# A decoder layer's expert results: placed by one-hot products on the chip instead of scattered to DRAM

## The edit

The scatter to `y_dram`, its filling with zeros ahead of the stream, and the reading back of the choices are gone. ScalarE now writes the result, 64 rows to a group, into a `float32r` tile (the high part) and VectorE the difference to PSUM (the low part) into the other 64 partitions. VectorE builds a one-hot matrix of slots by tokens, TensorE multiplies it with high and low parts stacked, for three tiles of token rows, and VectorE adds each, times its gate, to `acc`. In item i of the loop the products for the result of expert i - 1 stand between the `w_up` chunks of expert i + 1; in the last item no chunk lies between them. Only the core of the diff is shown.

```diff
-            sp.wait_ge(xg_clear, 1)
-            for n in range(NT * TOPK // 128):
-                sp.dma_start(y_dram[n * 128:n * 128 + 128], xg).then_inc(slots_clear, 16)
...
+            def rows_out_to(i, m, at, many_slots):
                 def product(groups):
+                    for c in range(2):
                         for g in range(groups):
+                            last = mm(psum[0:MT[m], at + c, :], to_token[:, g, m * 128:m * 128 + MT[m]], y_split[:, g, c], g == 0, g == groups - 1)
+                    last.then_inc(out_full, 1)
...
             def item(i, begin, end):
                 here = is_many(i)
+                def between(groups):
+                    if groups:
+                        up_chunk(i + 1, 0, groups)
+                        up_chunk(i + 1, 1, groups)
+                    turn_second(i, here)
+                    if groups:
+                        up_chunk(i + 1, 2, groups)
+                        up_chunk(i + 1, 3, groups)
+                    pe.wait_ge(turned_read, i * 2 + 2)
+                    for m in range(3):
+                        if not begin:
+                            if m:
+                                pe.wait_ge(out_read, i * 3 - 3 + m)
+                            else:
+                                pe.wait_ge(low_ready, i)
+                            rows_out_to(i - 1, m, 6, before)
+                        if groups:
+                            up_chunk(i + 1, 4 + m, groups)
+                    if groups:
+                        up_chunk(i + 1, 7, groups)
...
-            def result_copy(i, stored, many_slots):
+            def result_high(i, many_slots):
                 def group(g):
-                    if g == 0:
-                        act.wait_ge(down_used, i * 4 + 4)
-                        act.wait_ge(y_sent, stored * 16 + 16)
-                    rows = slice(g * HALF, (g + 1) * HALF)
-                    SE.activation(y_rows[rows, 0:512], psum[0:HALF, 4 + g, :], ACT.Copy)
-                    return SE.activation(y_rows[rows, 512:D], psum[HALF:CAP, 4 + g, :], ACT.Copy)
+                    for c in range(2):
+                        rows = slice(c * HALF, (c + 1) * HALF)
+                        last = SE.activation(y_split[rows, g, c], psum[rows, 4 + g, :], ACT.Copy)
+                    return last
...
+            def low_rows(i, e, many_slots, first):
+                def group(g):
+                    VE.tensor_tensor(to_token[:, g], token_iota, slot_token[:, g, bass.ds(i, 1)].to_broadcast([128, NT]), ALU.is_equal)
+                    for c in range(2):
+                        rows, other = slice(c * HALF, (c + 1) * HALF), slice((1 - c) * HALF, (2 - c) * HALF)
+                        last = VE.tensor_tensor(y_split[other, g, c], psum[rows, 4 + g, :], y_split[rows, g, c], SUB)
+                    return last
...
+            def add_rows(i, m, at):
+                M = MT[m]
+                dve.wait_ge(out_full, i * 3 + m + 1)
+                a = acc[0:M, m].rearrange("p (c n) -> p c n", c=2)
+                return VE.scalar_tensor_tensor(out=a, in0=psum[0:M, at:at + 2, :], scalar=gate_now[0:M, m], in1=a, op0=MUL, op1=ADD)
+            def combine(i):
+                dve.wait_ge(low_ready, i + 1)
+                for m in range(3):
+                    add_rows(i, m, 6).then_inc(out_read, 1)
...
                 hidden_rows(i0, 0, is_many(i0))
-                with dve.Fori(1, NE) as e:
+                low_rows(i0, 0, is_many(i0), r == 0)
+                hidden_rows(i0 + 1, 1, is_many(i0 + 1))
+                combine(i0)
+                with dve.Fori(2, NE) as e:
+                    low_rows(i0 + e - 1, e - 1, is_many(i0 + e - 1), False)
                     hidden_rows(i0 + e, e, is_many(i0 + e))
+                    combine(i0 + e - 1)
...
-            def scatter(i):
-                pool.wait_ge(y_ready, i + 1)
-                pool.indirect_dma_start(out=y_dram, out_offset=bass.IndirectOffsetOnAxis(ap=slots[:, i, 1:2].bitcast(u32), axis=0),
-                                        in_=y_rows, in_offset=None, bounds_check=NT * TOPK - 1, oob_is_err=False).then_inc(y_sent, 16)
...
                 for e in range(1, NE):
                     pool.wait_ge(x_turned, i0 + e)
                     gather(i0 + e)
-                    if e >= 2:
-                        scatter(i0 + e - 2)
-                scatter(i0 + NE - 2)
```

More of the change, by code:

```diff
@@ L149, in build @@
     from concourse import mybir
-    f32, i32, u32 = mybir.dt.float32, mybir.dt.int32, mybir.dt.uint32
+    f32, f32r, i32, u32 = mybir.dt.float32, mybir.dt.float32r, mybir.dt.int32, mybir.dt.uint32
     ALU, ACT, AX = mybir.AluOpType, mybir.ActivationFunctionType, mybir.AxisListType.X
@@ L169, in build @@
         early_part = ctx.enter_context(nc.sbuf_tensor("early", [128, 8 * SLOT], f32))
-        y_part = ctx.enter_context(nc.sbuf_tensor("y_part", [128, YCOLS], f32))
-        arena = ctx.enter_context(nc.sbuf_tensor("arena", [128, SIZE], f32))
+        with nc.sbuf_tensor("y_part", [128, YCOLS], f32) as y_part, nc.sbuf_tensor("arena", [128, SIZE], f32) as arena:
+            pass
+        y_two = ctx.enter_context(nc.sbuf_tensor("y_two", [128, 2, 2, 512], f32r))
+        ctx.enter_context(nc.sbuf_tensor("between", [128, YCOLS - 2 * D + SIZE - 2 * NT], f32))
+        to_token = ctx.enter_context(nc.sbuf_tensor("to_token", [128, 2, NT], f32r))
         page_ids = ctx.enter_context(nc.sbuf_tensor("page_ids", [1, NB * NPG], i32))
@@ L177, in build @@
         slot_dram = nc.dram_tensor("slot_dram", [CAP * ROUNDS * NE, ENTRY], i32).ap()
-        y_dram = nc.dram_tensor("y_dram", [NT * TOPK, D], f32).ap()
         conv_w = ctx.enter_context(nc.sbuf_tensor("conv_w", [128, 2, CK + 1], f32))
@@ L305, in build @@
         sg = hu[:, D:2 * D]
-        assert ec.at <= SIZE
-        y_rows = y_part[:, 0:D]
+        assert ec.at <= SIZE - 2 * NT
+        y_split = y_two
         ple = [y_part[:, 0:D], y_part[:, D:2 * D], uu.rearrange("p a b -> p (a b)")]
-        sel = arena[:, C0 + LAY["lower"][0]:C0 + LAY["lower"][0] + 3 * 128].rearrange("p (m n) -> p m n", m=3)
+        kept = Cut(C0 + LAY["tabnew"][0], C0 + LAY["headmask"][0])
+        token_iota = kept.take(NT)
+        kept = Cut(C0 + LAY["lower"][0], C0 + LAY["iota"][0])
+        slot_token, gate_now = kept.take(2, NI), kept.take(3, 1)
         assert LAY["headsum"][0] + 128 == LAY["lower"][0] + 3 * 128 and LAY["tabwin"][0] + KT * CAP <= NCONST
         x_sb = split(arena[:, C0 + LAY["tabwin"][0]:C0 + LAY["tabwin"][0] + KT * CAP], (KT, CAP))
[L313 to L316, removed]
+        ln2 = split(early_slot(2), (2, D))
         gates_sb = act_sb.rearrange("p a b -> p (a b)")[0:3 * NE, 0:NT]
@@ L344, in build @@
         gates_ready = sem("gates_ready")
-        sel_ready, last_full, last_read, weighed = sem("sel_ready"), sem("last_full"), sem("last_read"), sem("weighed")
+        slots_here, low_ready, out_full, out_read = sem("slots_here"), sem("low_ready"), sem("out_full"), sem("out_read")
         wo_shifted = sem("wo_shifted")
@@ L348, in build @@
         y_stored, var_ready, std_ready = sem("y_stored"), sem("var_ready"), sem("std_ready")
-        y_ready, y_sent, y_here, y_out = sem("y_ready"), sem("y_sent"), many("y_here", 3 * TOPK), sem("y_out")
+        y_ready, y_out = sem("y_ready"), sem("y_out")
         rows_out, states_out, wincopy_out, conv_out = sem("rows_out"), sem("states_out"), sem("wincopy_out"), sem("conv_out")
@@ L491, in _ @@
                 load_down(0, c)
+            sp.dma_start(ln2, A["ln"][:, 2:4]).then_inc(ln2_in, 16)
             def next_up(i, e):
@@ L517, in stream @@
                 next_down(i0 + NE - 1, NE - 1)
[L518 to L526, removed]
             stream(0)
-            with sp.If(n_items < NE + 1):
-                choices_in()
             with sp.If(n_items > NE):
@@ L927, in turn_second, with up_chunk, up_first @@
                     turn_hidden(i, 1)
-            def up_product(i, ks, many_slots):
+            def up_chunk(i, k, groups):
+                pe.wait_ge(w_here[k], i * 16 + 16)
+                for g in range(groups):
+                    for b in range(2):
+                        for c in range(2):
+                            last = mm(psum[half[c], 2 * g + b, :], x_sb[:, k, g * HALF:(g + 1) * HALF],
+                                      chunk_in[k][:, c * FF + b * 512:c * FF + b * 512 + 512], k == 0, k == KT - 1)
+                last.then_inc(up_used, 1)
+            def up_first(i, many_slots):
+                with pe.If(many_slots > 0):
+                    for k in range(KT):
+                        up_chunk(i, k, 2)
+                with pe.If(many_slots < 1):
+                    for k in range(KT):
+                        up_chunk(i, k, 1)
+            def rows_out_to(i, m, at, many_slots):
                 def product(groups):
-                    for k in ks:
-                        pe.wait_ge(w_here[k], i * 16 + 16)
```

(145 more changed lines are left out.)

## What the kernel has to compute

```python
def moe_ffn(h2d, w_router, b_router, w_up, b_up, w_down, b_down):
    logits = jnp.dot(h2d, w_router) + b_router
    top_v, top_e = lax.top_k(logits, TOP_K)          # 4 of 32 experts
    gate = jax.nn.softmax(top_v, axis=-1)
    ...                                              # rows sorted by expert, in blocks
    def expert_block(args):
        xblk, e = args
        hu = jnp.dot(xblk, w_up[e]) + b_up[e]        # 1024 -> 2 x 1024
        g = jnp.minimum(hu[:, 0::2], SWIGLU_LIMIT)
        u = jnp.clip(hu[:, 1::2], -SWIGLU_LIMIT, SWIGLU_LIMIT)
        act = (u + 1.0) * g * jax.nn.sigmoid(SWIGLU_ALPHA * g)
        return jnp.dot(act, w_down[e]) + b_down[e]   # 1024 -> 1024
    ...
    out = zeros.at[row_tok].add(yb * row_gate[:, None])

# in decoder_layer
ffn = moe_ffn(h, ...)
ple = (p @ w_ple) * sigmoid(h @ w_plg)
y = layer_norm(DEEPNORM_ALPHA * h + ffn + ple, ln2_g, ln2_b)
```

## The kernel as it stood

| | |
|---|---|
| median time | 1512.99 us |
| time of the profiled execution | 1514.79 us |
| its span in the trace | 1513.1 us |
| TensorE busy | 1281.3 us (85%) |
| VectorE busy | 381.3 us (25%) |
| ScalarE busy | 247.6 us (16%) |
| moved by DMA | 503.61 MB, 333 GB/s mean |
| mean granted clock of TensorE | 0.934 of full speed |

### Profiler output for the unedited kernel

One profiled execution on the slowest core, in us unless ns is written; L12 is line 12 of the kernel. 1 busy time (PEld: TensorE's weight loads), 2 busy tenths in 40 slices (PEclk: granted clock), 3 DMA queues, 4 the chain that ended last, 5 costly groups with the idle time before them and its releaser, 6 DMA issues.

```text
span 1513.1 us, 18449 instructions
## 1 busy us (share of the span) xinstructions
PE 1281.3 (85%) x5903; PEld 557.1 (37%) x5904; DVE 381.3 (25%) x816; ACT 247.6 (16%) x421; POOL 279.5 (18%) x415
## 2 busy tenths in 40 slices
PE   5995688888998987787998878877899999998983
PEld 3673567564443322222332222222233333332321
DVE  0147652757443010000020000100001110101016
ACT  0012321532111111111111111111111111111112
POOL 5405889820030010000000000100000010001000
PEclk9998787567989999999999999999999999999997
DMA  9985472252847999999999999999999999999974
GB/s 350 369 281 154 135 254 90 99 152 87 330 140 280 415 419 416 416 416 414 411 407 408 403 400 416 403 410 400 398 418 392 369 412 417 414 409 408 407 236 158
DMA packets 126245, 503.61 MB, mean 333 GB/s; under 512 B 21146, under 2 KB 46315, under 8 KB 92322
## 3 DMA queue, kind: packets, MB, share of 16 engines
q1 hardware_dynamic: 105586, 459.80, 76.9%
q0 software_dynamic: 14624, 29.06, 5.7%
q10 hardware_dynamic: 5984, 14.11, 2.7%
HBM read 499.43 MB, written 30.96 MB: 351 GB/s over the span
## 4 chain that ended last, share of the span: by engine, by line
PE 34%; SPq 28%; DMA 23%; DVE 8%; issue 4%; ACT 1%; POOL 0%; ACTq 0%; DVEq 0%; POOLq 0%
PE psum L541 31%; SPq L462 11%; DMA arena<-in_w_up 10%; SPq L457 10%; DMA early<-in_w_down 6%; SPq L395 5%; DMA arena<-in_w_down 3%; PE psum L544 3%; DMA arena<-h_dram,arena 1%; DVE arena L1339 1%; DMA early<-in_pages 1%; DMA early<-y_dram 1%; SPq L392 1%; DVE arena L1310 0%; DVE arena L1435 0%
## 5 line engine op out<-in xcount | busy, mean ns | idle before, releaser
L541 PE MATMUL psum<-arena 128*64 128x512 f32 (+11 forms) x2878 | 666.4, 535 | 110.4 <-DMA arena<-in_w_up 58.8
L541 PE MATMUL psum<-early,arena 128*64 128x512 f32 (+1 forms) x1928 | 470.2, 603 | 54.3 <-DMA early<-in_w_up 25.7
L541 PEld LDWEIGHTS psum<-arena 128*64 128x64 f32 (+5 forms) x2878 | 286.5, 165 | 461.9 <-issue 264.3
L541 PEld LDWEIGHTS psum<-early,arena 128*64 128x64 f32 (+1 forms) x1928 | 141.1, 140 | 352.5 <-issue 227.2
L1809 DVE TENSOR_TENSOR arena<-psum,arena 128x512 f32<-128x512 f32 x37 | 25.6, 692 | 864.2 <-PE psum L544 864.2
L1980 POOL DMA_INDIRECT y_dram<-y_part,arena x31 | 31.3, 1011 | 906.8 <-ACT y_part L1240 816.8
L544 PE MATMUL psum<-arena 128*128 128x128 f32 (+4 forms) x797 | 121.2, 301 | 41.8 <-ACT arena L1109 32.3
L544 PEld LDWEIGHTS psum<-arena 128*128 128x128 f32 (+4 forms) x797 | 94.7, 151 | 107.0 <-issue 95.1
L1231 ACT ACTIVATE arena<-psum 128x1024 f32<-128x1024 f32 x27 | 27.7, 1025 | 410.0 <-PE psum L541 410.0
L1937 POOL TENSOR_SCALAR arena<-arena,conv_w 128x256 f32<-128x256 f32 (+1 forms) x120 | 84.2, 702 | 11.8
L1938 POOL TENSOR_TENSOR arena<-arena 128x256 f32<-128x256 f32 (+1 forms) x120 | 67.6, 563 | 10.0
(11 more groups left out here) (213 smaller groups left out, 517.9 us busy)
## 6 DMA issues: line engine op xcount, KB each, us to landing
early<-in_w_up SPq DMA_DIRECT2D x128, 1024.0 KB, 19.3
arena<-in_w_up SPq DMA_DIRECT2D x128, 1024.0 KB, 23.8
arena<-in_w_down SPq DMA_DIRECT2D x64, 1024.0 KB, 27.7
early<-in_w_down SPq DMA_DIRECT2D x64, 1024.0 KB, 24.1
early<-in_pages SPq DMA_DIRECT2D x160, 128.0 KB, 2.9
arena<-in_w_in ACTq DMA_DIRECT2D x23, 512.0 KB, 7.3
y_dram<-arena SPq DMA_DIRECT2D x10, 512.0 KB, 16.3
arena<-in_pages POOLq DMA_DIRECT2D x32, 128.0 KB, 7.4
```

The lines of the kernel that those rows point to most:

```text
L541: return TE.matmul(out, lhsT, rhs, start=start, stop=stop, skip_group_check=True)
```

## A guess before measuring

Weight transfers were taken to bound most of the expert stream, TensorE only around two-group experts and from 1391 us to the last product. Terms: -12.8 + 3 + 3 + 8 - 4 = -3 us, giving 1510 us, range 1496 to 1523.

## Measured

New time over old: 1.0149, so slower.

The changed kernel takes 1537.13 us (median of 4 runs, 1528.83 to 1537.54) against 1511.87 us for the kernel before beside it: a ratio of 1.0149, 95% interval 1.0111 to 1.0187. The profiled execution took 1537.33 us with a span of 1535.2 us. I had forecast 1510 us, within 1496 to 1523.

What follows compares the result with a forecast made beforehand.

Steps and rivals of the forecast that it cites:

- The scatter is worth its bytes, 12.8 us: Expert stream: removing 31 scatters, nearly 1280 rows of 4 KB, 5.2 MB at 405 GB/s, saves 12.8 us of transfers.
- Filling with zeros ahead of the stream gives nothing: Before the expert stream: the zero filling lies beside TensorE work, so removing it should gain nothing.
- A product takes 0.23 to 0.46 us: TensorE, each one-hot float32r product: half of one to one 0.46 us instruction; six to a group, 1.4 to 2.8 us.
- Where transfers bound the stream, the products hide; around two-group experts I give back 3 us: Expert stream: products cost nothing where weight transfers set the pace; 3 us lost around two-group experts, where TensorE is full.
- The last down product starts 8 us later, two groups add 3 us: Stream's end from 1391 us: two groups' products add 3 us; low parts and alternating products and additions delay it 8 us.
- The end behind the last product becomes 4 us shorter: Behind the last down product: reading choices and weighing go, the three additions stay, 4 us back.
- Slower, if a product takes a full float32 product's time: 1535 us: Whole stream, strongest way to slower: TensorE then lacks slack throughout, 1535 us; slower by over 0.5% had chance 0.25.

## Looking back

### Why the prediction was wrong

I forecast 1510 us, a small gain; the change made the kernel 1.49% slower, 1537 against 1512 us. The main cause: in the second half of the expert stream and in its last item TensorE had next to no idle time (it waited 13 us for weights in 372 us, and 5 us once the scatter is gone). So nearly all of the new products' time there, and new waits for VectorE, came on top. The added work costs 3.7% of the time, and removing the scatter gives back only 2.2%. Taking the scatter out of the old kernel alone gave a ratio of 0.9776; all of the change with its products cut to 16 columns gave 0.9956; the whole change 1.0149. So by the run times: minus 34 us for the scatter, plus 27 us for everything else of the change but the products' columns, plus 29 us for these, each with an interval of some 7 to 9 us either way. By the traces, from the first expert's hidden rows to the end: minus 29, plus 28, plus 21 us. Both say the same of the cause; the sizes are uncertain by that much.

- *The scatter is worth its bytes, 12.8 us.* The sign was right and the size wrong: 34 us by the run times, 29 by the traces. The transfers rose from 406 to 415 GB/s without it, so it cost more than its 5.2 MB. Why is open. Its queue shows 4,464 packets fewer without it, 144 for each of the 31 scatters, though an expert has only some 40 rows to store; the HBM writes that the profile counts fell by 16.25 MB, which is 31 x 128 rows of 4 KB. Both hint that the skipped rows of a scatter have a price, which is not shown: no kernel without skipped rows was run.
- *Filling with zeros ahead of the stream gives nothing.* It was not run by itself. The stream starts at the same time (first expert's hidden rows at 484.7 us before, 486.5 us after), so no gain from it is seen; but that time differs by up to 13 us between executions, and a small gain would not show.
- *A product takes 0.23 to 0.46 us.* Right at the low end: 0.23 us. I left out the changes between half-width and full-width form, 0.32 us three times an expert. With them six products cost 2.34 us and not 1.4, which still lies within the 1.4 to 2.8 us that I gave a group.
- *Where transfers bound the stream, the products hide; around two-group experts I give back 3 us.* This step failed. The first half holds: from the first to the second two-group expert the changed kernel takes 373.2 us, and 372.3 with its products cut to 16 columns. But the second half of the stream, from 1104 us on, was not transfers with a few full spots: TensorE waited for weights 13 us in 372 there, and without scatters 5 us. The 96 products there, shown as 33.8 us of busy time, had next to nowhere to hide. Between the third and the fourth two-group expert the old kernel without scatters kept TensorE busy for all of 120.4 us; the changed kernel takes 138.6. Of the 18.1 us more, 12.1 are 36 products with their changes of form, 3.9 waits for VectorE, and 1.7 a lower clock behind the longest wait. The row of the old trace that I read (144 of 145 us busy from 1100 us on) already said so; I took it for an island because the DMA engines were busy too. Two engines that are both full are a tie, and new work on one breaks it.
- *The last down product starts 8 us later, two groups add 3 us.* Right in kind, too small: 11 us forecast, 19 us measured. From the last two-group expert's up product to the end of the last down product the change takes 72.6 instead of 53.7 us. The wait for the last down product grew from 4.3 to 16.1 us, by 11.8 instead of 8: low parts, then hidden rows, then product and addition in turn. In the last part TensorE ran at half clock (2.07 us for four products that took 1.12 us in the stream), which the forecast did not price. With the products in separate banks, so that none waits for an addition, it was 12.2 us.
- *Not foreseen:* a gap of 3.6 us in that same end, with a chunk behind it that took 3 us longer at half clock, where TensorE's code jumps over the long body for a two-group expert. With that code cut into short branches the gap is gone, the end is 5.3 us shorter and the ratio 1.0092.
- *The end behind the last product becomes 4 us shorter.* It became 5.7 us shorter (37.8 to 32.1 us).
- *Slower, if a product takes a full float32 product's time: 1535 us.* The time came out near that by luck: the products are short, TensorE lacked slack in the second half without that, and the end cost more than forecast.

With the old kernel's order of work on VectorE, hidden rows first, the changed kernel was slower still (ratio 1.0230): the products then wait for the low parts.

What stays open: how the 28 us beside the products' columns and the scatter divide. By the traces some 16 us lie in the end, from the last two-group expert on (long branch, low parts, alternating additions), 10 us behind the two adjacent two-group experts (5.7 us of waits for VectorE, 4.6 us of changes of form and the short products left), some 5 us ahead of these, and 4 us come back behind the last down product. Narrowing VectorE's additions to 64 of 1024 columns took 6 us off the end, and separate banks and short branches 6 and 5 us; these overlap, and no kernel with all three was run.

### What to carry to other kernels

Before moving work from a DMA queue to an engine, read the slack of that engine stretch by stretch as its waits for transfers (here 13 us of 370 in the second half), not as a mean busy share, and remember that relieving the transfers takes that slack away too. Price a scatter by a run without it, not by the bytes that it stores (here 29 to 34 us against 12.8). Where a pipeline hides new work in each item, look for the item that has nothing to hide it behind: the last one paid 12 us.

### What the runs showed of the hardware

- A full-width float32r product of 128x512 took 0.23 us, half of one of the two instructions of a float32 product (0.46 us). Setting a group of such products between half-width column tiles cost 0.32 us each time.
- 31 indirect scatters of 5.2 MB in all cost 34 us by the run times and 29 us by the traces, beside transfers at 406 GB/s; no engine is shown waiting for them in the stream.
- A jump of TensorE over the long body of a branch showed 3.1 and 3.6 us of idle time, at its first use in the loop and at its first use behind it; a like jump ahead of the loop, over the same body without the products, showed none, and why is open. Behind the second the granted clock was 0.50 of full speed, the lower of its two levels (1.2 GHz). With short bodies neither gap was there.
